# Opening of a two-layer mixer and expert kernel: another order of the first transfers, and the first matrix in four pieces

### What does this kernel compute?

```
c_act = silu(c)
for l in range(2):
    mod = c_act @ w_ada[l] + b_ada[l]                 # 1024 -> 6 x 1024
    shift1, scale1, gate1, shift2, scale2, gate2 = split(mod, 6)
    u = x * (1.0 + scale1) + shift1                   # x: 256 tokens x 1024
    h = token_mixer(u, ...)       # first product: u @ w_in[l] (1024 x 7168)
    x = layer_norm(ALPHA * x + gate1 * h)
    u = x * (1.0 + scale2) + shift2
    h = grouped_moe(u, ...)       # 16 experts, top 2 of one group
    x = layer_norm(ALPHA * x + gate2 * h)
```

### Which lines change?

SyncE issues the modulation units in the order 0, 2, 1, 3 (first half of shift, first half of scale, then the second halves), with the biases, the tokens and the identity between the pairs. The mixer's first unit, which was issued third, is issued after all four, as four transfers of one chunk each with a semaphore each. ScalarE copies chunks 0 to 2 of it between the two halves of the tokens, and chunk 3 after the second half; before it copied the whole unit ahead of the tokens. VectorE stores two modulation units, then does the first half of `u` and of `u_lo`, and only then the units left. TensorE's order is the same, with unit 2 in second place and unit 1 in third; slot 2 is thereby read, and free for the mixer's third unit, after the second unit's sums.

```diff
+FIRST_ORDER = (0, 2, 1, 3)
...
-            first_ada(0)
-            first_ada(1)
-            first_unit(0)
+            first_ada(FIRST_ORDER[0])
+            first_ada(FIRST_ORDER[1])
             sp.dma_start(chan_sb[:], chan).then_inc(chan_in, 16)
             sp.dma_start(x_tok[:], x.rearrange("(n p) d -> p n d", p=P)).then_inc(tokens_in, 16)
             sp.dma_start(ident[:], consts[:, C_ID:C_ID + P]).then_inc(tokens_in, 16)
-            first_ada(2)
-            first_ada(3)
-            first_unit(1)
+            first_ada(FIRST_ORDER[2])
+            first_ada(FIRST_ORDER[3])
+            for c in range(CHUNKS):
+
+                sp.dma_start(w_raw(0)[:, chunk(c), :], unit_dram(0, 0)[:, chunk(c), :]).then_inc(
+                    first_chunk_in[c] if c < CHUNKS - 1 else unit_in[0], 16)
+            sp.dma_start(w_raw(1), unit_dram(1, 0)).then_inc(unit_in[1], 16)
...
-                        sp.wait_ge(first_full, 2 * u + 1)
+                        sp.wait_ge(first_full, 2 * FIRST_ORDER.index(u) + 1)
...
             def lower_unit(l, m):
...
-                unit_loaded(pool, l, u)
+                if (l, m) != (0, 0):
+                    unit_loaded(pool, l, u)
...
             def split_unit(l, m, chunks=range(CHUNKS)):
...
                 for c in chunks:
+                    if (l, m) == (0, 0):
+                        if c < CHUNKS - 1:
+                            act.wait_ge(first_chunk_in[c], 16)
+                        else:
+                            unit_loaded(act, l, u)
...
-            act.wait_ge(first_full, 1)
-            split_unit(0, 0)
...
                 for h in range(2):
                     if l == 0:
-                        act.wait_ge(first_drained, 6 + 2 * h)
+                        act.wait_ge(first_drained, 4 + 4 * h)
...
                     tokens_rounded(2 * h)
                     tokens_rounded(2 * h + 1)
+                    if l == 0:
+                        if h == 0:
+                            act.wait_ge(first_full, 1)
+                        split_unit(l, 0, range(3) if h == 0 else range(3, CHUNKS))
...
             first_sum(0)
             dve.wait_ge(chan_in, 16)
             first_store(0)
-            for n in range(1, NEXT - 1):
-                first_sum(n)
-                first_store(n)
+            first_sum(1)
+            first_store(1)
...
                 if l == 0:
-                    dve.wait_ge(first_drained, 6)
+                    dve.wait_ge(first_drained, 4)
                     turn(l, "turn1", SHIFT1, SCALE1, (1,))
+                    tokens_lower(0)
+                    first_sum(2)
+                    first_store(2)
                     first_sum(3)
-                    tokens_lower(0)
                     first_store(3)
                     dve.wait_ge(first_drained, 8)
                     turn(l, "turn1", SHIFT1, SCALE1, (3,))
...
-            def first_ada(n):
-
-                s = FIRST_SLOT[n]
+            def first_ada(i):
+
+                s = FIRST_SLOT[FIRST_ORDER[i]]
                 pe.wait_ge(unit_in[s], 16)
-                partial_sums(slot(s), psum[2 + n % 2], first_full)
-                pe.wait_ge(first_drained, 2 * n + 1)
-                ada(n, psum[6 + n % 2], True, first_full)
+                partial_sums(slot(s), psum[2 + i % 2], first_full)
+                pe.wait_ge(first_drained, 2 * i + 1)
+                ada(FIRST_ORDER[i], psum[6 + i % 2], True, first_full, i % 2)
```

More of the change, by code:

```diff
@@ L331, in build @@
         first_full, first_drained = sem("first_full"), sem("first_drained")
+        first_chunk_in = [sem(f"first_chunk_in{c}") for c in range(CHUNKS - 1)]
         consts_ready = sem("consts_ready")
@@ L450, in first_ada @@
                 sp.dma_start(slot(s), ada_v[0][:, :, n * HALF:(n + 1) * HALF]).then_inc(unit_in[s], 16)
-            def first_unit(u):
-                sp.dma_start(w_raw(u), unit_dram(u, 0)).then_inc(unit_in[u % RAW], 16)
-            first_ada(0)
-            first_ada(1)
-            first_unit(0)
+            first_ada(FIRST_ORDER[0])
+            first_ada(FIRST_ORDER[1])
             sp.dma_start(chan_sb[:], chan).then_inc(chan_in, 16)
@@ L708, in split_unit @@
                 u = UNIT[l][PRODUCTS[m]]
-                unit_loaded(act, l, u)
+                if (l, m) != (0, 0):
+                    unit_loaded(act, l, u)
                 alone(act)
                 for c in chunks:
+                    if (l, m) == (0, 0):
+                        if c < CHUNKS - 1:
+                            act.wait_ge(first_chunk_in[c], 16)
+                        else:
+                            unit_loaded(act, l, u)
                     if m >= 2:
@@ L1031, in norm_before, with first_sum, first_store @@
                         v.tensor_tensor(x_tok[:, t, :], x_tok[:, t, :], norm_in[:, row, :], op).then_inc(signal, 1)
[L1033 to L1041, removed]
+            def first_sum(i):
+                dve.wait_ge(first_full, 2 * i + 1)
+                v.transpose(ada_sum[:, i % 2, :], psum[2 + i % 2][:]).then_inc(first_drained, 1)
+            def first_store(i):
+                dve.wait_ge(first_full, 2 * i + 2)
+                ada_store(0, FIRST_ORDER[i], psum[6 + i % 2], True).then_inc(first_drained, 1)
             first_sum(0)
@@ L1501, in fill, with ada @@
                 ins.then_inc(bank_full, 1)
-            def ada(n, ps, turned_strips, full=bank_full):
-                acc = ada_sum[:, n % 2, :]
+            def ada(n, ps, turned_strips, full=bank_full, at=None):
+                acc = ada_sum[:, n % 2 if at is None else at, :]
                 if ADA_PARTS[n] in (2, 5):
```

### Where does the old version spend its time?

One profiled execution on the slowest core, in us unless ns is written; L12 is line 12 of the kernel. 1 busy time (PEld: TensorE's weight loads), 2 busy tenths in 40 slices (PEclk: granted clock), 3 DMA queues, 4 the chain that ended last, 5 costly groups with the idle time before them and its releaser, 6 DMA issues.

```text
span 1305.4 us, 22607 instructions
## 1 busy us (share of the span) xinstructions
PE 1218.9 (93%) x8884; PEld 952.6 (73%) x8885; DVE 685.6 (53%) x1331; ACT 452.8 (35%) x611; POOL 569.0 (44%) x261
## 2 busy tenths in 40 slices
PE   4999999999998999989988999999999799999985
PEld 1898999999976555545557989999999575555542
DVE  0285988554147334343443759891547654344435
ACT  1534333456523212121253442534564232121211
POOL 3697976689920000000037978868898000000000
PEclk8899999999999999999988999999999899999998
DMA  9877676657759999999659567745473789979994
GB/s 349 291 283 258 211 282 218 243 209 259 284 196 402 351 416 423 420 420 424 247 206 343 188 214 283 248 149 175 167 280 119 304 343 410 424 308 418 425 422 164
DMA packets 114125, 384.22 MB, mean 294 GB/s; under 512 B 4545, under 2 KB 4929, under 8 KB 104833
## 3 DMA queue, kind: packets, MB, share of 16 engines
q1 hardware_dynamic: 112064, 371.88, 74.3%
q0 software_dynamic: 1984, 11.27, 2.3%
HBM read 382.09 MB, written 1.05 MB: 294 GB/s over the span
## 4 chain that ended last, share of the span: by engine, by line
PE 81%; DMA 8%; DVE 6%; ACT 2%; issue 1%; SPq 1%; POOL 0%; DVEq 0%; ACTq 0%
PE bank L1546 40%; PE bank L1764 16%; PE bank L1788 8%; PE bank L1543 7%; DMA ring<-in_w 6%; PE bank L1716 2%; PE bank L1730 2%; PE bank L1519 2%; DVE bank L967 2%; DMA ring<-in_w_ada 2%; DMA ring<-in_w_in 1%; ACT shared L851 1%; PE bank L1776 1%; PE bank L1801 1%; DVE shared L1429 1%
## 5 line engine op out<-in xcount | busy, mean ns | idle before, releaser
L578 POOL TENSOR_TENSOR w_lo<-ring,w_hi 128x1024 fp32r<-128x1024 f32 x224 | 552.6, 2502 | 422.6 <-DVE shift_ln L1464 281.6
L718 ACT ACTIVATE w_hi<-ring 128x1024 fp32r<-128x1024 f32 x224 | 227.4, 1054 | 357.3 <-PE bank L1546 136.2
L1546 PE MATMUL bank<-u_hi,w_hi 128*128 128x256 f32 x1152 | 332.4, 289 | 5.8 <-DVE ya_lo L1107 2.7
L1546 PE MATMUL bank<-u_lo,w_hi 128*128 128x256 f32 x1152 | 328.5, 285 | 0.0
L1546 PE MATMUL bank<-u_hi,w_lo 128*128 128x256 f32 x1152 | 328.3, 285 | 0.0
L1764 PE MATMUL bank<-ring,shared 128*64 128x256 f32 x2112 | 235.3, 380 | 6.7 <-DMA ring<-in_w 6.7
L1546 PEld LDWEIGHTS bank<-u_hi,w_hi 128*128 128x128 f32 x1152 | 223.2, 194 | 15.6 <-issue 10.6
L1764 PEld LDWEIGHTS bank<-ring,shared 128*64 128x64 f32 x2112 | 152.7, 137 | 97.8 <-issue 17.4
L1546 PEld LDWEIGHTS bank<-u_lo,w_hi 128*128 128x128 f32 x1152 | 223.3, 194 | 0.8 <-issue 0.8
L1546 PEld LDWEIGHTS bank<-u_hi,w_lo 128*128 128x128 f32 x1152 | 223.1, 194 | 0.0
L967 DVE SCALAR_TENSOR_TENSOR bank<-shared,chan_sb,bank 128x256 f32<-128x256 f32 x464 | 183.7, 481 | 0.4
(11 more groups left out here) (242 smaller groups left out, 1524.7 us busy)
## 6 DMA issues: line engine op xcount, KB each, us to landing
ring<-in_w SPq DMA_DIRECT2D x92, 2048.0 KB, 14.4
ring<-in_w_in SPq DMA_DIRECT2D x28, 2048.0 KB, 11.1
ring<-in_w_ada SPq DMA_DIRECT2D x24, 2048.0 KB, 8.2
ring<-in_w_gate SPq DMA_DIRECT2D x12, 2048.0 KB, 9.0
ring<-in_w_branch SPq DMA_DIRECT2D x12, 2048.0 KB, 7.9
shared<-in_w SPq DMA_DIRECT2D x4, 2048.0 KB, 8.5
ring<-in_w_o SPq DMA_DIRECT2D x4, 2048.0 KB, 10.6
shared<-in_rows POOLq DMA_DIRECT2D x3, 1024.0 KB, 5.1
```

What stands on the lines that cost most here:

```text
L578: nc.gpsimd.tensor_tensor(w_lo[:, u % RAW, chunk(c), :], w_raw(u)[:, chunk(c), :], w_hi[:, m % 2, chunk(c), :], ALU.subtract).then_inc(w_l ...
L718: nc.scalar.activation(w_hi[:, m % 2, chunk(c), :], w_raw(u)[:, chunk(c), :], ACT.Copy).then_inc(w_hi_ready, 1)
L1546: ins = mm(banks[i][:, j * T:(j + 1) * T], w[:, k, at_m * P:(at_m + 1) * P], a[:, k, :], **flags)
```

### How fast was the old version?

| | |
|---|---|
| time, median of 3 runs | 1305.51 us (1305.19 to 1306.7) |
| the profiled execution's own time | 1307.12 us |
| its span | 1305.4 us |
| TensorE (PE) busy | 1218.9 us, 93% |
| VectorE (DVE) busy | 685.6 us, 53% |
| GpSimd (POOL) busy | 569.0 us, 44% |
| ScalarE (ACT) busy | 452.8 us, 35% |
| chain that ended last | PE 81%, DMA 8%, DVE 6%, ACT 2% |
| mean granted TensorE clock | 0.978 |
| PE waiting in L1519 for `w_ada` transfers | 12.9 us in 4 waits |

### What was expected?

The prediction took transfers to bound the opening, TensorE waiting for the last modulation matrix. Starting the first product at 35.0 instead of 39.7 us gains 4.7 us, less 0.3 us for small gaps: 1301.1 us, range 1299.8 to 1303.4 us.

### Faster or slower?

Faster: a run takes 0.56% less time than it did.

| | before | after |
|---|---|---|
| time, median (4 runs each) | 1305.66 us (1305.19 to 1306.7) | 1296.84 us (1294.76 to 1299.28) |
| ratio | | 0.9944, 95% interval 0.9924 to 0.9964 |
| all timed runs of this study, mean | 1303.7 us (66 runs, 1298.65 to 1308.43) | 1298.9 us (25 runs, 1294.58 to 1303.63) |
| span of the profiled execution | 1305.4 us | 1297.5 us |
| PE busy, granted clock | 1218.9 us, 0.978 | 1214.0 us, 0.985 |

The changed kernel is faster: by 8.8 us between the medians of the first four runs each, and by 4.8 us (plus or minus 1.25 us, from the spread of the two sets) between the means of all runs of both kernels; without that first comparison the means are 4.3 us apart (plus or minus 1.35 us). Why the two numbers differ is most of what follows.

The account below looks back on a forecast made before the run.

Parts of the forecast that it names:

- 2 MB are worth 5.4 us in the queue: Opening transfers: moving the mixer's first matrix behind the last modulation matrix brings the latter from 35.33 to about 30 us.
- the split moves onto the path and ends level with the sums: Opening: first quarter lands at about 31.4 us, ScalarE 1.0 and GpSimd 2.3 us, ready about 34.7 us, like the sums.
- TensorE isn't held again: First mixer product: later quarters come every 2.35 us, while TensorE takes 2.8 us for a quarter's 24 matmuls.
- the gain passes to the end one for one: All code after the opening: later work follows TensorE, so the 4.7 us gain reaches the end, less 0.3 us.
- the same sum: Whole kernel: product start 39.7 - 35.0 = 4.7 us gained, less 0.3 us for small gaps.

Follow-up runs that it names:

- the two later comparisons: Two later timings on one chip, unchanged and altered kernels beside the kernel before; changed kernel 1300.36 us (9 runs) in one, 1298.85 us (12 runs) in the other.

### Why the mechanism was forecast rightly and the time was not

The forecast was 1301.1 us, 4.4 us under the 1305.5 us measured for the kernel before. The first four runs of the changed kernel gave 1296.84 us, outside of the range from 1299.8 to 1303.4 us.

**The main cause of the gain** of 4.8 us (all runs together) is that TensorE's first mixer product starts earlier, since the last modulation matrix no longer waits behind the mixer's first matrix; that one now comes after it, in four pieces. The product started at 39.70 and 39.48 us in two traces of the kernel before, and at 35.10, 34.76 and 34.46 us in three of the changed one: 4.8 us earlier by the means. The forecast said 39.70 to 35.0 us. With the product held back until 42.02 us and all else of the change in place, the kernel took 1309.1 us, more than the 1303.9 us of the kernel before; so the change's other parts gain nothing that shows without that start. Four pieces at the matrix's old place in the queue weren't tried.

**That 2 MB are worth 5.4 us in the queue**: right. The last modulation matrix was there at 30.12 us in place of 35.33, 5.2 us earlier.

**That the split moves onto the path and ends level with the sums**: right. GpSimd's subtraction for the first quarter of the matrix was forecast to end at 34.7 us; it ended at 34.96 us in the first trace. In the three traces of the changed kernel the chain of waits came twice by GpSimd's split and once by the modulation sums. The pieces carry this: with the matrix at the same place in one transfer the product started at 38.90 us and the kernel took 1305.55 us against the 1303.88 us of the kernel before, no gain. Letting shift and scale take turns is the small part: with the two halves of the shift first the product started at 35.63 us and the kernel took 1299.96 us, 3.9 us under the kernel before by medians and 2.5 us by means.

**That TensorE isn't held again** by the later quarters: right. While GpSimd split the last of them TensorE had 37 matmuls in 4.20 us, and 86 from 43 to 53 us, as before, though GpSimd's four subtractions took 10.3 us in place of 9.28.

**That the gain passes to the end one for one**: right on the average of many runs, and not in the comparison that the forecast was for (below). Both kernels run the same 8884 matmuls in the same order of steps. In the first two traces the lead of the changed kernel stood at 4.54 us at the 1000th matmul and 4.64 us when the experts began. Across the kernels the mean time follows the start of the 1000th matmul. The times are those of the two later comparisons (the spreads leave 0.6 to 1.5 us of doubt in each mean):

| kernel | 1000th matmul, us | mean time, us |
|---|---|---|
| changed (3 traces, 21 runs) | 155.2 | 1299.2 |
| changed, old order of units | 158.0 | 1300.8 |
| before (2 traces, 62 runs) | 160.9 | 1303.5 |
| changed, one transfer | 160.9 | 1304.6 |
| changed, product held | 163.9 | 1308.4 |

**The step that failed** is the last one, "later work follows TensorE, so the gain should reach the end": it put everything that happens behind the opening at nothing, and the range left 1.3 us below the forecast for it. In the first comparison (four runs of each kernel) the time fell by 8.8 us and not by 4.4. Its two traces show the gain growing where the change touches nothing: of a lead of 7.82 us at the last matmul 3.3 us came after the 1000th, 1.7 us of it between the layers. This part isn't steady. The same instructions, from the 1000th matmul to the last, took 1130.4, 1127.3 and 1132.3 us in three traces of the changed kernel, 1133.7 and 1132.9 us in two of the kernel before, and 1133.9, 1135.3 and 1127.7 us in the three kernels with one part of the change altered.

The range stood on three runs of the kernel before, 1305.19 to 1306.7 us. Timed 66 times in all, that kernel went from 1298.65 to 1308.43 us, with a mean of 1303.7 us; put against itself it gave a ratio of 1.0002 with an interval of 0.9984 to 1.002, some 2.3 us either way. The changed kernel went from 1294.58 to 1303.63 us. With 1303.7 us to start from the same sum gives 1299.3 us, and 1296.84 us would still lie outside of its range, so the level alone isn't the miss. Pooled, the gain is 4.8 us (1303.7 less 1298.9, plus or minus 1.25 us), and the forecast of 4.4 us lies in it.

**Where such a remainder sits** the traces show in part. The largest visible part is the clock granted to TensorE. From the 7240th matmul to the last, eight traces took 258.0 to 260.7 us with 3.4 to 6.2 us of it at the low level, and followed that time nearly one for one. The opening has it too: in the changed kernel the stretch from its first product to the 1000th matmul took 121.4 us where the clock was low at its start, and 119.9 us in the two traces where it was high. Another part is not the clock: in the first expert stage, where it was never low, the traces differ by 1.75 us, mostly at one wait for the transfer of an expert's matrix. Nor does every loss reach the end: in the stretch from 674 to 678 us the kernel before had 0.57 and 15 matmuls in one execution, 1.00 and 28 in another, and 0.16 us of the 1.28 us between them was left at the 5000th matmul.

**What stays open.** The first comparison's runs lie on the far side of the later ones for both kernels (1305.8 against 1303.5 us before, 1296.9 against 1299.2 us after, by means); whether that is chance or the chip and moment of that comparison wasn't tried. For the changed kernel the clock goes with it, 0.984 by the mean of those four runs against 0.982 in the later 21. For the kernel before chance alone is an unlikely account: its four runs and its profiled one (1307.12 us) all lie at or above 1305.19 us, which only 15 of the 62 later ones reach. So it isn't shown where the 4 us beyond the pooled gain came from. In two of three traces of the changed kernel the product began at the high clock and in neither of the two of the kernel before. Whether the change favours this was only seen, in five traces, and not tested; it would be worth up to 1.5 us, and would be part of the gain. The held kernel was some 2 us slower against the kernel before than its start explains, at the edge of what its seven runs can tell.

### What carries over to other kernels?

In an opening bound by one queue, load last what is wanted last, and cut the load that ends the path into the pieces in which its consumers work: here the order alone gained nothing, and the same order with four pieces gained 4 to 5 us. Before forecasting a time to the third of a per cent, ask how far apart executions of the kernel lie: three close runs told nothing of a spread of ten microseconds, and the n-th instruction's start, laid side by side in two traces, shows where a lead arises, while a second trace of the same kernel shows how much of it is spread.

### What did the runs show of the hardware?

**TensorE's clock differs between executions of one program.** The traces record only two levels, 1.00 (2.4 GHz) and 0.50 (1.2 GHz); a value such as 0.57 is the mean of a stretch that holds both. The first product's matmuls followed each other every 0.21 us at the low level and every 0.12 us at the high one. The Trainium skill (TensorE: Matmul & The Clock Gate, "What's actually happening") names the same two rates and says that the point at which a kernel warms up varies from run to run; this case agrees, with the product beginning low in one trace of the changed kernel and high in the other two.

**GpSimd's split slows VectorE's.** In the opening of the kernel before the two engines' subtractions lay apart. With the change `u_lo` of the second half of the tokens is written while GpSimd splits the first matrix. VectorE's rows for it, before and then after, for the first and the second half:

```profile
39.00 1.25 DVE L1056 TENSOR_TENSOR u_lo<-u_ch,u_hi 128x512 fp32r<-128x512 f32 x2
...
42.58 1.29 DVE L1056 TENSOR_TENSOR u_lo<-u_ch,u_hi 128x512 fp32r<-128x512 f32 x2 [0.72 <-ACT u_hi L739]
```

```profile
23.02 1.29 DVE L1066 TENSOR_TENSOR u_lo<-u_ch,u_hi 128x512 fp32r<-128x512 f32 x2 [0.51 <-ACT u_hi L746]
...
36.83 3.81 DVE L1066 TENSOR_TENSOR u_lo<-u_ch,u_hi 128x512 fp32r<-128x512 f32 x2 [1.81 <-ACT u_hi L746]
```

The pair took 3.81 us in place of 1.29, and 5.58 us in the second trace; one subtraction went up to 2.88 us from 0.65. The size has a pattern, worked out from all eight traces: in 28 cases VectorE's subtraction started while one of GpSimd's ran, and in all 28 it ended 0.55 to 0.63 us after that one had ended, a little less than the 0.65 to 0.70 us that it takes alone. The other way round, GpSimd's subtractions that started while one of VectorE's was under way took 2.8 to 2.9 us in place of 2.3 to 2.4. So it looks as if the one that starts first holds up the other until it ends; no run was made to test that. The kernel before has such cases too, in its second mixer at 674 us, with 2.86 us for one subtraction. The Trainium skill (GPSIMD Engine Reference, "Key points") says that GpSimd shares its SBUF interfaces with VectorE, with contention for VectorE instructions that have two SBUF inputs; the trace agrees, as this one has two. It cost TensorE nothing in the opening, whose matmuls follow each other without a gap for all of the first matrix in the three traces of the changed kernel, but I had not counted it.
